# Banded attention with a sink in a six-layer transformer kernel: from one head to a pair of heads in an item

## The edit

An item is now a pair of heads (one in partitions 0 to 63, one in 64 to 127) and a block of queries: 16 items. The two heads' scores lie in two neighbouring banks, which are claimed together. The sink is one more column of the scores, behind the keys: a product of one row of ones with one sink, for each head. The query projection is scaled on its way out of PSUM, so the exponential takes no scale. One reduction over both banks gives the negated maxima; the sum of the exponentials now holds the sink. The copy of the transposes and the output of the values cover both heads at once. The exponentials and the scaling by the reciprocal stay one for each head.

```diff
             def scores(i, banks):
-                    hd, z = divmod(i, 2)
+                    n, z = divmod(i, 2)
                     nk = (z + 1) * P
...
-                    pe.e.matmul(bank.ap[:, 0:nk], q.q[r, hd // 2, z * P:(z + 1) * P], q.k[r, hd // 8, 0:nk], start=True, stop=False)
-                    if z == 1:
-                        pe.e.matmul(bank.ap[:, 0:P], ident, con("mask_band"), start=False, stop=False)
-                    return pe.e.matmul(bank.ap[:, nk - P:nk], ident, con("mask_after"), start=False, stop=True)
+                    for c, bank in enumerate(banks):
+                        r = slice(64 * c, 64 * c + 64)
+                        pe.e.matmul(bank.ap[:, nk:nk + 1], ones[64 * c:64 * c + 1, :], Setup.sinks[64 * c:64 * c + 1, 2 * n + c:2 * n + c + 1])
+                        pe.e.matmul(bank.ap[:, 0:nk], q.q[r, n, z * P:(z + 1) * P], q.k[r, n // 4, 0:nk], start=True, stop=False)
+                    for bank in banks:
+                        if z == 1:
+                            pe.e.matmul(bank.ap[:, 0:P], ident, con("mask_band"), start=False, stop=False)
+                        m = pe.e.matmul(bank.ap[:, nk - P:nk], ident, con("mask_after"), start=False, stop=True)
+                    return m
...
                 def values(i, bank, pt):
-                    for b in range(z + 1):
-                        m = pe.e.matmul(bank.ap[r, 0:P], q.v[:, b, c], pt[:, b * P:(b + 1) * P], start=(b == 0), stop=(b == z))
+                    for c in range(2):
+                        for b in range(z + 1):
+                            m = pe.e.matmul(bank.ap[64 * c:64 * c + 64, 0:P], q.v[:, b, 64 * (n // 4):64 * (n // 4) + 64],
+                                            pt[:, ((z + 1) * c + b) * P:((z + 1) * c + b + 1) * P], start=(b == 0), stop=(b == z))
...
                 def weigh(i):
-                    act.e.activation(q.p[i % 4][:, 0:nk], bank_of[("score", "swa", i)][:, 0:nk], ACT.Exp, bias=nm, scale=q.sc,
-                                     accum_out=rs).then_inc(*up("act_exp", "swa", i))
-                    act.e.activation(es, Setup.sinks[:, hd:hd + 1], ACT.Exp, bias=nm).then_inc(*up("act_exp", "swa_sink", i))
+                    for c in range(2):
+                        act.e.activation(q.p[i % 4][:, c, 0:nk], bank_of[("scores", "swa", i)][:, c, 0:nk], ACT.Exp, bias=stats[:, n0 + c:n0 + c + 1],
+                                         accum_out=stats[:, n0 + 2 + c:n0 + 3 + c]).then_inc(*up("act_exp", "swa", i, c))
...
                 def look(i):
-                    dve.e.tensor_reduce(m0, bank_of[("score", "swa", i)][:, 0:(z + 1) * P], AX, ALU.max).then_inc(*up("dve_step", "s_row_max", i))
-                    after(("dve_step", "s_row_max", i))
-                    dve.e.tensor_scalar(nm, m0, -q.sc, Setup.unsinks[:, hd:hd + 1], ALU.mult, ALU.min).then_inc(*up("dve_step", "s_max", i))
+                    dve.e.tensor_reduce(nm, bank_of[("scores", "swa", i)][:, :, 0:(i % 2 + 1) * P + 1], AX, ALU.max, negate=True).then_inc(*up("dve_step", "s_max", i))
...
                 def settle(i):
-                    dve.e.tensor_tensor(rs, rs, es, ALU.add).then_inc(*up("dve_step", "s_den", i))
-                    after(("dve_step", "s_den", i))
-                    dve.e.reciprocal(rs, rs).then_inc(*up("dve_step", "s_recip", i))
+                    dve.e.reciprocal(ri, rs).then_inc(*up("dve_step", "s_recip", i))
                     after(("dve_step", "s_recip", i))
-                    dve.e.tensor_scalar(p, p, rs, None, ALU.mult).then_inc(*up("dve_weight", "swa", i))
+                    for c in range(2):
+                        p = q.p[i % 4][:, c, 0:(i % 2 + 1) * P]
+                        dve.e.tensor_scalar(p, p, ri[:, c:c + 1], None, ALU.mult).then_inc(*(up("dve_step", "s_first", i) if c == 0 else up("dve_weight", "swa", i)))
```

More of the change, by code:

```diff
@@ L353, in build @@
             ang, turns, red = c.give(S), c.give(S), c.give(S)
-            sinks, unsinks = small[:, 96:112], small[:, 112:128]
+            sinks = small[:, 96:112]
             neg_lam, ln_means = small[:, 24:25], small[:, 0:8]
@@ L373, in build @@
             kk = c.give(S)
-            p = c.many(4, S)
-            pt = c.many(3, S)
-            sc = 64 ** -0.5
+            p = [ap.rearrange("p (c n) -> p c n", c=2) for ap in c.many(4, 2 * (S + 2))]
+            pt = c.many(3, 2 * S)
         class Hgrn:
@@ L651, in head_norm, with attend @@
                     head_square(tag, k, width, scratch)
-            def attend(tag, n, scores, blocks, p, pt, values, value_freed, score_freed, between={}):
+            def attend(tag, n, scores, blocks, weights, pt, values, score_freed, between={}, claim_scores=None):
                 for i in range(n + 4):
                     if i < n:
-                        bank = claim(scratch, "score", *tag, i)
-                        scores(i, bank).then_inc(*up("pe_score", *tag, i))
-                        bank.freed = [score_freed(i)]
+                        banks = claim_scores(i) if claim_scores else claim(scratch, "score", *tag, i)
+                        scores(i, banks).then_inc(*up("pe_score", *tag, i))
+                        for bank in banks if claim_scores else [banks]:
+                            bank.freed = [score_freed(i)]
                     if i in between:
@@ L664, in attend @@
                         for b in range(blocks(i - 2)):
-                            m = pe.e.transpose(bank.ap[:, b * P:(b + 1) * P], p[(i - 2) % 4][:, b * P:(b + 1) * P], ident)
+                            m = pe.e.transpose(bank.ap[:, b * P:(b + 1) * P], weights(i - 2, b), ident)
                         m.then_inc(*up("pe_turn", *tag, i - 2))
@@ L673, in attend, with blocks_of @@
                         bank.freed = [("act_out", *tag, m)]
+            def blocks_of(p):
+                return lambda i, b: p[i % 4][:, b * P:(b + 1) * P]
             def turn_decays(tag, lf):
@@ L857, in branch @@
                     bank.freed = [("dve_mixed", l, c, n)]
-                attend(("fox", l), 8, fox_scores, lambda i: i % 2 + 1, q.p, q.pt, fox_values, "act_out", lambda i: ("act_exp", "fox", l, i),
+                attend(("fox", l), 8, fox_scores, lambda i: i % 2 + 1, blocks_of(q.p), q.pt, fox_values, lambda i: ("act_exp", "fox", l, i),
                        {2 * c + 1: (lambda c=c: mix_gate(0, c)) for c in range(4)})
@@ L878, in setup @@
                 pe.e.matmul(bank.ap[:, 0:16], ones[64:65, :], rows[:, 256:272]).then_inc(*up("pe_small", "sinks"))
-                bank.freed = [("dve_step", "unsinks")]
+                bank.freed = [("dve_step", "sinks")]
                 bank = claim(proj, "ln_means")
@@ L945, in mlstm @@
                 between.update({5 + j: (lambda j=j: g_piece(j)) for j in range(4)})
-                attend(("mlstm",), 8, scores, lambda i: i % 2 + 1, q.p, q.pt, values, "act_out", lambda i: ("dve_step", "m_prod", i), between)
+                attend(("mlstm",), 8, scores, lambda i: i % 2 + 1, blocks_of(q.p), q.pt, values, lambda i: ("dve_step", "m_prod", i), between)
                 head_norm(("mlstm",), 8, 2)
@@ L984, in swa, with claim_scores, scores @@
                 bank.freed = [("dve_step", "swap_sin", "sk")]
-                def scores(i, bank):
-                    hd, z = divmod(i, 2)
+                def claim_scores(i):
+                    scratch.n += scratch.n % 2
+                    m = scratch.n % 4
+                    bank_of[("scores", "swa", i)] = banks_a[:, m:m + 2, :]
+                    return [claim(scratch, "score", "swa", i, c) for c in range(2)]
+                def scores(i, banks):
+                    n, z = divmod(i, 2)
@@ L988, in scores @@
                     nk = (z + 1) * P
-                    r = slice(64 * (hd % 2), 64 * (hd % 2) + 64)
-                    pe.wait_ge(*at("dve_step", "rope", "sq", hd // 4))
+                    pe.wait_ge(*at("dve_step", "rope", "sq", n // 2))
                     pe.wait_ge(*at("dve_step", "sk", 1, 1))
-                    pe.e.matmul(bank.ap[:, 0:nk], q.q[r, hd // 2, z * P:(z + 1) * P], q.k[r, hd // 8, 0:nk], start=True, stop=False)
-                    if z == 1:
-                        pe.e.matmul(bank.ap[:, 0:P], ident, con("mask_band"), start=False, stop=False)
@@ L995, in scores @@
-                    return pe.e.matmul(bank.ap[:, nk - P:nk], ident, con("mask_after"), start=False, stop=True)
+                    pe.wait_ge(*at("dve_step", "sinks"))
+                    for c, bank in enumerate(banks):
+                        r = slice(64 * c, 64 * c + 64)
+                        pe.e.matmul(bank.ap[:, nk:nk + 1], ones[64 * c:64 * c + 1, :], Setup.sinks[64 * c:64 * c + 1, 2 * n + c:2 * n + c + 1])
+                        pe.e.matmul(bank.ap[:, 0:nk], q.q[r, n, z * P:(z + 1) * P], q.k[r, n // 4, 0:nk], start=True, stop=False)
@@ L997, in values @@
+                    for bank in banks:
[3 more added lines that the diff above has]
+                    return m
```

(69 more changed lines are left out.)

## What the kernel has to compute

```python
def swa_mixer(h, positions, w_in, sinks, w_out):
    ...
    scale = B_HEAD_DIM ** -0.5

    def block(args):
        qi, ki, vi, n = args
        s = jnp.einsum('bqhgd,bkhd->bhgqk', qi, ki, preferred_element_type=F32_2) * scale
        ...
        valid = (rel >= 0) & (rel < B_WINDOW) & (kpos >= 0)[None, :]
        s = jnp.where(valid, s, -jnp.inf)
        mx = jnp.maximum(s.max(-1, keepdims=True), sink)
        p = jnp.exp(s - mx)
        p = p / (p.sum(-1, keepdims=True) + jnp.exp(sink - mx))
        return jnp.einsum('bhgqk,bkhd->bqhgd', p, vi.astype(F32_2))
    ...
    return out.astype(w_out.dtype) @ w_out
```

## Where the time went without the edit

| | |
|---|---|
| median of 3 runs | 2587.68 us (2585.83 to 2588.8) |
| profiled execution | 2586.35 us |
| its span in the profile | 2584.6 us |
| mean granted clock of TensorE | 0.963 |
| TensorE busy | 2387.6 us (92%) |
| VectorE busy | 1744.2 us (67%) |
| ScalarE busy | 1222.4 us (47%) |
| scores of the first and last banded item (start of the exponential) | 1484.5 and 1561.1 us |

### Its profile

How to read it: one execution, slowest core, us unless ns; L and a number is a source line. 1 busy time by engine, 2 the same in 40 slices (tenths; PEclk the granted TensorE clock), 3 DMA queues, 4 the chain that set the end, 5 groups by cost and what they waited for, 6 DMA issues and landing times.

```text
span 2584.6 us, 43745 instructions
## 1 busy us (share of the span) xinstructions
PE 2387.6 (92%) x18398; PEld 2273.1 (88%) x18398; DVE 1744.2 (67%) x2880; ACT 1222.4 (47%) x1916; POOL 383.5 (15%) x370
## 2 busy tenths in 40 slices
PE   2999979999999799997999899999998999997998
PEld 1998979999989799986999778999998999876997
DVE  4775868877758777765766677765787755564444
ACT  3454445555544454544544455444645434445443
POOL 1020140011201410100300203102002201103101
PEclk9999989999999899988999999999999999998999
DMA  7664757766648667752577413774732754322552
GB/s 283 220 225 151 278 196 261 275 247 216 213 158 284 222 246 291 259 197 106 216 274 288 152 66 142 277 283 180 276 116 99 289 200 163 115 82 78 200 180 82
DMA packets 74110, 522.32 MB, mean 202 GB/s; under 512 B 8214, under 2 KB 8250, under 8 KB 12730
## 3 DMA queue, kind: packets, MB, share of 16 engines
q1 hardware_dynamic: 73914, 519.53, 55.6%
HBM read 518.45 MB, written 1.05 MB: 201 GB/s over the span
## 4 chain that ended last, share of the span: by engine, by line
PE 83%; DVE 6%; ACT 3%; POOL 3%; DMA 2%; issue 2%; SPq 0%; POOLq 0%; DVEq 0%; ACTq 0%
PE banks_b L455 16%; PE banks_b L456 16%; PE banks_b L457 16%; PE banks_a L601 5%; PE banks_a L599 5%; PE banks_a L600 5%; PE banks_b L490 2%; PE banks_b L491 2%; PE banks_b L492 2%; PE banks_b L473 2%; PE banks_b L474 2%; PE banks_b L479 1%; DVE w L1738 1%; DMA raw<-in_w_mg 1%; DMA raw<-in_w_ada 1%
## 5 line engine op out<-in xcount | busy, mean ns | idle before, releaser
L1738 DVE TENSOR_TENSOR w<-raw,w 128x1024 fp32r<-128x1024 f32 (+1 forms) x716 | 840.8, 1215 | 409.4 <-ACT w L1184 408.8
L455 PE MATMUL banks_b<-h,w 128*128 128x256 f32 x3208 | 926.2, 289 | 28.9 <-POOL h L2485 16.5
L456 PE MATMUL banks_b<-h,w 128*128 128x256 f32 x3208 | 915.5, 285 | 0.0
L457 PE MATMUL banks_b<-h,w 128*128 128x256 f32 x3208 | 915.2, 285 | 0.0
L1184 ACT ACTIVATE w<-raw 128x1024 fp32r<-128x1024 f32 (+1 forms) x716 | 693.4, 1018 | 337.5 <-PE banks_a L601 104.9
L455 PEld LDWEIGHTS banks_b<-h,w 128*128 128x128 f32 x3208 | 623.7, 194 | 36.1 <-issue 22.6
L456 PEld LDWEIGHTS banks_b<-h,w 128*128 128x128 f32 x3208 | 624.0, 195 | 3.0 <-issue 2.9
L457 PEld LDWEIGHTS banks_b<-h,w 128*128 128x128 f32 x3208 | 623.7, 194 | 0.0
L1755 DVE CUSTOM_DVE_ANT_0 raw<-raw,c_rows 128x1024 f32<-128x1024 f32 x288 | 382.1, 1363 | 34.4 <-DMA raw<-in_w_ada 19.4
L599 PE MATMUL banks_a<-y,w 128*128 128x256 f32 x1056 | 299.8, 284 | 0.0
L601 PE MATMUL banks_a<-y,w 128*128 128x256 f32 x1056 | 298.8, 283 | 0.0
(11 more groups left out here) (358 smaller groups left out, 3397.8 us busy)
## 6 DMA issues: line engine op xcount, KB each, us to landing
raw<-in_ada_w SPq DMA_DIRECT2D x96, 1024.0 KB, 5.0
raw<-in_ffn_in SPq DMA_DIRECT2D x88, 1024.0 KB, 4.9
raw<-in_w_ada SPq DMA_DIRECT2D x48, 1024.0 KB, 4.9
raw<-in_w_up SPq DMA_DIRECT2D x44, 1024.0 KB, 4.9
raw<-in_ffn_out SPq DMA_DIRECT2D x44, 1024.0 KB, 4.9
raw<-in_w_in SPq DMA_DIRECT2D x40, 1024.0 KB, 4.9
raw<-in_w_mg SPq DMA_DIRECT2D x24, 1024.0 KB, 5.1
raw<-in_w_down SPq DMA_DIRECT2D x22, 1024.0 KB, 4.9
```

Source lines behind the costliest of these rows:

```text
L455: pe.e.matmul(out, w[:, k, 0, c], act[:, k0 + k, 0, :], start=(k == 0), stop=False)
L456: pe.e.matmul(out, w[:, k, 0, c], act[:, k0 + k, 1, :], start=False, stop=False)
L457: m = pe.e.matmul(out, w[:, k, 1, c], act[:, k0 + k, 0, :], start=False, stop=(k == kts - 1))
L1738: dve.e.tensor_tensor(lo, raw, hi.bitcast(F32), ALU.subtract).then_inc(*up("dve_w_lo", t, z))
```

## A guess before measuring

The prediction took TensorE to bound the banded attention: +0.49 us for each of 16 items (+7.8 us), less 3 us for overlap, plus 1.5 us for the last item, gives +6.3 us on 2587.68: 2594 us, range 2583 to 2602.

## Measured

New time over old: 1.0016, so close to no change.

The changed kernel takes 2590.90 us, the median of 17 executions (2589.32 to 2598.95), against 2587.68 us before, 3.2 us more by the medians. The ratio over all the fast executions is 1.0016, 95% interval 1.0008 to 1.0023, so it is slower by 0.16%, some 4 us; one of the 17 executions of the kernel before, 2696.23 us, ran in a slow state and is left out of it. The profiled execution has a span of 2588.7 us against 2584.6.

The account below looks back on a forecast made before the run.

Parts of the forecast that it names:

- TensorE sets the pace, VectorE and ScalarE do not: Banded attention: TensorE busy 18.67 of 19.00 us, VectorE 13.72, ScalarE 10.35; work taken off the latter two earns nothing.
- A one-row product costs 0.36 us, the score products keep 0.41 each: Banded attention on TensorE: 32 new one-row products cost 0.22 plus 0.14 us each, 0.72 for a pair; scores stay at 0.41.
- strongest way to the other side: Banded attention: one-row products cost almost nothing and neighbouring heads' products overlap fully, for 2581 us; no chance of its own given.
- Pairing saves 0.23 us for each item, 3.7 us: Banded attention on TensorE: weight-shape changes into and out of the value products come once per pair, saving 0.23 us.
- 3 us for overlap as a guess: Banded attention: the two heads' products use different rows and columns of the array and may partly overlap, 3 us off.
- The longer last item costs 1.5 us, a guess: End of the banded attention: the last item's chain is of double width, adding 1.5 us.

## Looking back

### Why the prediction was right in its sum and wrong in its parts

The forecast was 2594 us, 6.3 us or 0.24% slower, and the kernel came out at 2590.9 us against 2587.68, slower by 0.16%. That is within 0.2%, which had a chance of 0.34; the largest, 0.49, stood on slower by over 0.2%. The bottleneck was right. The sum and its sign were luck: the forecast made the pairing itself a loss, where at the full clock it is a small gain, and left out a fall of TensorE's clock that cost more than this gain. The stage below is the banded attention, from the first load of its scores to the first load of the output projection; a pair of items is one of 128 and one of 256 keys.

- **TensorE sets the pace, VectorE and ScalarE do not: right.** With half the reductions and no sink exponentials VectorE waited 41.5 us for scores in this stage, against 13.5 us before, and the stage did not get shorter from its freed time. With the one-row products taken out (and so the sink left out of the result), at the same item width, the kernel took 2567.3 us.
- **A one-row product costs 0.36 us, the score products keep 0.41 each: right in kind.** It measured 0.31 us, 9.9 us for 32 where the forecast had 11.5, and the score products stayed at 0.41 us over 128 keys and 0.63 over 256. The forecast wrote 0.41 for all 32 score products; that changes nothing in its sum, but its strongest way to the other side (2581 us, with full overlap and one-row products that cost almost nothing) took off 6.6 us for half of them, which at 0.41 and 0.63 are 8.3 us.
- **Pairing saves 0.23 us for each item, 3.7 us: too small.** The forecast counted only two changes of the shape of the weights. In truth the value products of both heads, which write different partitions, take the time of one head's: 0.37 us instead of twice 0.36, and 0.59 instead of twice 0.58, 0.92 us for a pair of items or 7.4 us in all. The forecast took off 3 us for overlap as a guess. With the heads' values written to the same partitions their loads took 0.41 and 0.85 us instead of 0.20 and 0.42, and the stage got 5.1 us more work. At the full clock the changed form needs 6.66 us for a pair of items against 6.90 before: 1.9 us less over 8 pairs, where the forecast had 4.8 us more.
- **The longer last item costs 1.5 us, a guess: too much.** At the full clock (read in the kernel with the one-row products first in its first ten items alone, whose last items have the changed form) the last pair takes 10.58 us up to the output projection, against 10.22 before. That is 0.36 us more where a steady pair is 0.24 less, so the double width costs about 0.6 us there.
- **The clock: not in the forecast.** TensorE fell to 1.2 GHz at 1549 us and stayed there until 1566 us; the kernel before held 2.4 GHz from 1500 us to the end of the stage. An item of 128 keys took 4.68 us there instead of 2.67, the item of 256 keys ahead of it 6.75 instead of 3.99 from its first load to the next item's, and the last item 6.18 instead of 3.40 up to its value products: 7.6 us in all.

**The main cause.** The stage is 4.8 us longer in the profiled execution: the clock's fall costs 7.6 us, and the pairing gives 2.8 us back, of which the steady pairs show 1.9. The stage splits accordingly: up to the first load of the last piece of the query projection, ahead of the fall, it is 2.1 us shorter than before (47.94 against 50.06 us), and from there on 6.9 us longer (38.89 against 32.00 us). That the fall has this price is shown by the profiled executions of three other kernels, in which it did not come: with the value products' overlap taken away the stage grew by 5.1 us of work and yet was 2.9 us shorter; with the two heads' one-row products moved ahead of the score products in the last six items alone it was 12.0 us shorter, of which the order gives 4.9; with that order in the first ten items alone 16.7 us shorter, of which the order gives 8.2. What is left over is 8.0, 7.1 and 8.5 us; the last holds a little of the start of the stage too, where the clock rose sooner (0.78 on average from 1482 to 1500 us, against 0.65).

**Why the change did not gain.** The pairing could have been worth some 18 us, sink included. The one-row product stands between the two heads' score products and has another shape than they have, and this keeps both kinds from running side by side. With the one-row products of both heads first and then the score products of both heads, the same instructions take 2569.8 us, 0.65% less than before; a pair of items takes 5.03 us instead of 6.66. With the sink column as a product of 64 rows, of the same shape as the scores, the old order takes 2570.2 us. By the Trainium skill, page "TensorEngine Tiling (Array Packing)", section "Key Properties", changing the tiling mode drains TensorE, while different tiles of one mode load and multiply in parallel. The traces agree, if the one-row product counts as another mode than the 64-row scores: the four loads of the two heads' score products take 0.30 us when nothing stands between them; with a one-row product between the heads they take 0.29 us twice, and the second starts 0.72 us after the first.

**What stays open.** What brings the clock down. The last items of the kernel with the better order in its first ten have the same products at the same pace as those of the changed kernel, and ran at 2.4 GHz. TensorE counts as 100% busy from 1540 to 1550 us in the changed kernel, and in the 12 us ahead of the fall no weight load waited over 0.33 us for anything, nor over 0.17 us for another engine, so no longer pause for other engines stands ahead of it. And the fall, or its absence, is seen in one profiled execution of each kernel only. Over the whole kernel the mean granted clock was 0.957 to 0.962 in the 17 executions of the changed kernel, lowest (0.957 and 0.958) in the two slowest, 2598.95 and 2595.64 us, and 0.963 in the profiled one before. It varies in one and the same kernel: of 13 later executions of the kernel before the two slowest, 2591.88 and 2592.2 us, had 0.961, the others 0.962 or 0.963 with a median of all of 2587.6 us. So the fall may come in some executions of a kernel and not in others. The price of the fall is shown, its trigger is not.

### What to carry to other kernels

When products of two heads lie in different rows or columns of the array, issue them back to back with nothing of another shape between; a tiny product of one row counts as another shape, and where the order cannot be changed, giving it the rows of its neighbours is cheaper than keeping it small (2570.2 against 2590.9 us here). Read from the weight loads, not from busy time, whether they overlap: four loads in the time of two. And compare the granted clock of the stage in both traces before a difference of a few us is put down to the instructions.

### What the runs showed of the hardware that had not been expected

- A product with one row and one column, ahead of a 64-row product, takes 0.31 us at 2.4 GHz from its first load to the next product's, more than a 128-row product of 128 columns behind its own kind, 0.22 us. With 64 rows, the shape of its neighbours, it adds 0.22 us for both heads together.
- Value products of two heads that write 64 output partitions each overlap fully when the halves differ: eight loads take 0.42 us, and 0.85 us when both heads write the same half.
- The clock fell to 1.2 GHz in a stretch in which TensorE had no wait longer than 0.33 us on its weight loads for 12 us before, and stayed there for 17 us; a kernel with the same last items kept 2.4 GHz through them in its profiled execution.
